# A two-layer hybrid decoder trunk: order of the small work in start and mixers

**Profiler page.** The page is one execution under the profiler, slowest core; times in us unless marked ns, Lnnn a source line. Parts: engine busy times, 40 slices in busy tenths (PEclk is TensorE's granted clock), DMA queues, the critical chain, the costliest instruction groups (busy, mean ns, idle before and its releaser), DMA issues.

```text
span 1915.2 us, 30597 instructions
## 1 busy us (share of the span) xinstructions
PE 1852.3 (97%) x9956; PEld 1565.6 (82%) x9956; DVE 1537.7 (80%) x1986; ACT 1207.2 (63%) x1589; POOL 44.0 (2%) x58
## 2 busy tenths in 40 slices
PE   4999999999999999999999999999999999999996
PEld 3889887799997798877788888888888888888885
DVE  6688767655456776665899999999999999999997
ACT  2545444454445445444687787878878788787884
POOL 3000000000000000000300000000000000000000
PEclk9999999999999999999999999999999999999998
DMA  9887776566665676757599999999999999999992
GB/s 294 264 243 230 234 238 222 156 192 180 196 187 163 200 221 179 219 181 246 175 395 394 363 384 342 394 371 363 378 348 388 373 359 378 353 388 371 351 380 106
DMA packets 327016, 545.87 MB, mean 285 GB/s; under 512 B 20836, under 2 KB 138026, under 8 KB 326938
## 3 DMA queue, kind: packets, MB, share of 16 engines
q1 hardware_dynamic: 318354, 534.85, 81.3%
q0 software_dynamic: 2528, 7.34, 1.2%
q10 hardware_dynamic: 6056, 2.66, 0.5%
HBM read 542.63 MB, written 2.15 MB: 284 GB/s over the span
## 4 chain that ended last, share of the span: by engine, by line
PE 86%; DVE 8%; ACT 3%; issue 2%; DMA 1%; SPq 0%; DVEq 0%; ACTq 0%
PE ps L1296 26%; PE ps L1298 26%; PE ps L1297 26%; DVE w_lo L1921 2%; PE ps L1538 2%; DVE mod L1931 2%; PE ps L1676 1%; PE ps L1493 1%; ACT w_hi L1031 1%; PE ps L1513 1%; DMA raw<-in_w_mod 1%; ACT prob L1091 1%; DVE merged L2068 1%; PE ps L1500 0%; DVE lifted L2065 0%
## 5 line engine op out<-in xcount | busy, mean ns | idle before, releaser
L2191 DVE TENSOR_TENSOR e_lo<-e_raw,e_hi 128x1024 fp32r<-128x1024 f32 x672 | 788.2, 1222 | 28.4 <-ACT e_hi L1179 9.9
L1179 ACT ACTIVATE e_hi<-e_raw 128x1024 fp32r<-128x1024 f32 x672 | 701.7, 1062 | 141.8 <-PE ps L1298 141.8
L1296 PE MATMUL ps<-e_hi,xg_hi 128*128 128x512 f32 x896 | 353.8, 395 | 1.1 <-issue 0.6
L1298 PE MATMUL ps<-e_hi,xg_lo 128*128 128x512 f32 x896 | 349.4, 390 | 0.0
L1297 PE MATMUL ps<-e_lo,xg_hi 128*128 128x512 f32 x896 | 348.6, 389 | 0.0
L1921 DVE TENSOR_TENSOR w_lo<-raw,w_hi 128x1024 fp32r<-128x1024 f32 x184 | 219.5, 1199 | 101.9 <-ACT w_hi L1031 99.6
L1296 PE MATMUL ps<-ht_hi,w_hi 128*128 128x256 f32 x864 | 249.3, 289 | 7.7 <-ACT vals L1067 4.7
L1298 PE MATMUL ps<-ht_hi,w_lo 128*128 128x256 f32 x864 | 245.0, 284 | 0.0
L1297 PE MATMUL ps<-ht_lo,w_hi 128*128 128x256 f32 x864 | 245.0, 284 | 0.0
L1031 ACT ACTIVATE w_hi<-raw 128x1024 fp32r<-128x1024 f32 x184 | 189.0, 1036 | 77.1 <-PE ps L1298 53.5
L1298 PEld LDWEIGHTS ps<-e_hi,xg_lo 128*128 128x128 f32 x896 | 168.1, 188 | 36.0
(11 more groups left out here) (261 smaller groups left out, 2323.8 us busy)
## 6 DMA issues: line engine op xcount, KB each, us to landing
e_raw<-in_w_exp_gate SPq DMA_DIRECT2D x224, 512.0 KB, 5.5
e_raw<-in_w_exp_up SPq DMA_DIRECT2D x224, 512.0 KB, 6.0
e_raw<-in_w_exp_down SPq DMA_DIRECT2D x224, 512.0 KB, 5.5
raw<-in_w_in SPq DMA_DIRECT2D x136, 512.0 KB, 5.0
raw<-in_w_mod SPq DMA_DIRECT2D x96, 512.0 KB, 5.0
raw<-in_w_ff_gate SPq DMA_DIRECT2D x22, 512.0 KB, 4.6
raw<-in_w_ff_up SPq DMA_DIRECT2D x22, 512.0 KB, 4.2
raw<-in_w_ff_down SPq DMA_DIRECT2D x22, 512.0 KB, 4.4
```

Source lines behind the costliest of these rows:

```text
L1179: A(e_hi[:, hl, :], e_raw[:, slot, :], copy).then_inc(e_high, 1)
L1296: mm(dst, lhs[0], rhs[0], start=start, stop=False)
L1298: return mm(dst, lhs[1], rhs[0], start=False, stop=stop)
L2191: TT(e_lo[:, k % HE, :], e_raw[:, k % RE, :], e_hi[:, k % HE, :].bitcast(F32), ALU.subtract)\
```

**Timings so far.**

- median of 3 runs: 1919.12 us (1917.49 to 1920.71)
- the profiled execution: time, span: 1916.95 us, 1915.2 us
- granted clock of TensorE, mean: 0.995
- busy: PE, DVE, ACT, POOL: 97%, 80%, 63%, 2%
- DMA: 545.87 MB, mean 285 GB/s
- chain that ended last: PE 86%, DVE 8%, ACT 3%, issue 2%, DMA 1%

**Reference program.**

```python
for l in range(DEPTH):                     # DEPTH = 2
    mod = silu(c) @ w_mod[l] + b_mod[l]    # (1, 6*1024)
    sh1, sc1, g1, sh2, sc2, g2 = split(mod)
    h = rms_norm(x, norm_mix_g[l]) * (1.0 + sc1) + sh1
    x = x + g1 * hybrid_mixer(h, ...)      # A: 4 heads differential, B: 3x6 dilated, C: 6 forgetting
    h = rms_norm(x, norm_ffn_g[l]) * (1.0 + sc2) + sh2
    x = x + g2 * (swiglu(h) if l == 0 else moe_swiglu(h))   # 8 experts, top 2
return rms_norm(x, final_norm_g)

# in hybrid_mixer
proj = h @ w_in                            # q, k, v of all branches, forget logits, gates
oa = rms_norm(diff_attention(...), subln_g) * (1.0 - lam_init)
merged = gate_a * (oa @ w_br_a) + gate_b * (ob @ w_br_b) + gate_c * (oc @ w_br_c)
return merged @ w_out
```

**Modification.** In the mixers' list:

- norm_out of two tasks of A moves from behind turn_probs of the next task to behind the weighing of the task after that, ahead of its finish.
- turn_out is put four tasks behind instead of three, and the last ones are spread over one more unit.
- In tasks 0 to 7 units of w_mod are placed only behind turn_probs.
- After a group of products that uses both PSUM banks, the next qk product starts with bank 0.

In the start stage:

- 13 loads of small parameters move from ScalarE's queue, where they were issued behind the squares, to GpSimd's, behind the first column sums; three of four loads of gains move there too.
- VectorE takes three units of w_mod between the Newton steps of the first norm, and does the scales behind all units.
- TensorE takes the first column sums ahead of the transposes of x.

```diff
         ops += [("weigh", None, dict(t=t))]
+        if t in (3, 5, 7, 9):
+            ops += [("norm_out", None, dict(t=t - 3))]
         if t:
             ops += [("finish", None, dict(t=t - 1))]
-        ops += f[:cut] + [("turn_out", None, dict(t=t - 3))] * (t > 2) + [("turn_probs", None, dict(t=t))]
-        if t in (2, 4, 6, 8):
-            ops += [("norm_out", None, dict(t=t - 2))]
+        ops += f[:cut] + [("turn_out", None, dict(t=t - 4))] * (t > 3) + [("turn_probs", None, dict(t=t))]
         ops += f[cut:] + [("values", None, dict(t=t))]
     final = merge(2, 0) + merge(2, 1)
-    ops += [("turn_out", None, dict(t=17))] + final[:1] + [("turn_out", None, dict(t=18)), ("finish", None, dict(t=19))]
+    ops += [("turn_out", None, dict(t=16))] + final[:1] + [("turn_out", None, dict(t=17)), ("finish", None, dict(t=19))]
+    ops += final[1:2] + [("turn_out", None, dict(t=18))]
+    final = final[1:]
     ops += final[1:2] + [("turn_out", None, dict(t=19))] + final[2:]
...
         t = o[2]["t"] if o[0] == "scores" else t
+        if o[0] == "turn_probs" and t < 8:
+            places[t] = []
...
                     self.bank = [self.bank[0] + 1, self.bank[1] + 1]
+                    self.qk_turn = 0
...
# GpSimd (loads: the list that ScalarE had)
             with nc.allow_non_contiguous_dma(reason="gains as columns"):
-                for n, g_ in enumerate((norm_mix_g[0], norm_ffn_g[0], norm_mix_g[1], norm_ffn_g[1])):
-                    pool.dma_start(gcol[:, n, :], g_.rearrange("(kb p) -> p kb", p=P)).then_inc(gcol_landed, 16)
+                pool.dma_start(gcol[:, 0, :], norm_mix_g[0].rearrange("(kb p) -> p kb", p=P)).then_inc(gcol_landed, 16)
             pool.wait_ge(col_sums, 2)
+            with nc.allow_non_contiguous_dma(reason="a few small parameters"):
+                for dst, src in loads:
+                    pool.dma_start(dst, src).then_inc(consts_landed, 16)
             mod_begin(1, 0, 2)
...
+                for n, g_ in ((1, norm_ffn_g[0]), (2, norm_mix_g[1]), (3, norm_ffn_g[1])):
+                    pool.dma_start(gcol[:, n, :], g_.rearrange("(kb p) -> p kb", p=P)).then_inc(gcol_late, 16)
...
# ScalarE, behind the squares
-            with nc.allow_non_contiguous_dma(reason="a few small parameters"):
-                for dst, src in loads:
-                    act.dma_start(dst, src).then_inc(consts_landed, 16)
...
# TensorE
+            sum_columns(0, 0)
             turn_x(0)
-            sum_columns(0, 0)
...
# VectorE, newton (three steps)
-                for _ in range(3):
+                for k in range(3):
+                    if k < len(between):
+                        use(between[k])
                     step(TT(t, y, y, ALU.mult))
...
# VectorE, start
-            norm_factors(0)
-            for u in units[6:12]:
+            norm_factors(0, units[6:9])
+            for u in units[9:]:
                 use(u)
             scales(0)
-            for u in units[12:]:
-                use(u)
```

More of the change, by code:

```diff
@@ L582, in trunk @@
         gcol_landed = sem("gcol_landed")
+        gcol_late = sem("gcol_late")
         gate_mm = sem("gate_mm")
@@ L849, in _ @@
             g = nc.gpsimd
+            loads = [
+                (subg[:, 0, :], subln_g[0].partition_broadcast(P)),
+                (subg[:, 1, :], subln_g[1].partition_broadcast(P)),
+                (bf[:, 0, :], b_forget[0].partition_broadcast(P)),
+                (bf[:, 1, :], b_forget[1].partition_broadcast(P)),
+                (wf[:, 0], w_in[0, :, FC:GC].rearrange("(kb p) n -> p kb n", p=P)),
+            ]
+            loads += [(lamv[:, l, k, :], v[l].partition_broadcast(P))
+                      for l in range(DEPTH) for k, v in enumerate((lam_q1, lam_k1, lam_q2, lam_k2))]
             g.memset(rel[:], 0.0).then_inc(rel_cleared, 1)
@@ L874, in _ @@
             with nc.allow_non_contiguous_dma(reason="gains as columns"):
-                for n, g_ in enumerate((norm_mix_g[0], norm_ffn_g[0], norm_mix_g[1], norm_ffn_g[1])):
-                    pool.dma_start(gcol[:, n, :], g_.rearrange("(kb p) -> p kb", p=P)).then_inc(gcol_landed, 16)
+                pool.dma_start(gcol[:, 0, :], norm_mix_g[0].rearrange("(kb p) -> p kb", p=P)).then_inc(gcol_landed, 16)
             pool.wait_ge(col_sums, 2)
+            with nc.allow_non_contiguous_dma(reason="a few small parameters"):
+                for dst, src in loads:
+                    pool.dma_start(dst, src).then_inc(consts_landed, 16)
             mod_begin(1, 0, 2)
-            with nc.allow_non_contiguous_dma(reason="two narrow matrices"):
+            with nc.allow_non_contiguous_dma(reason="gains as columns, two narrow matrices"):
+                for n, g_ in ((1, norm_ffn_g[0]), (2, norm_mix_g[1]), (3, norm_ffn_g[1])):
+                    pool.dma_start(gcol[:, n, :], g_.rearrange("(kb p) -> p kb", p=P)).then_inc(gcol_late, 16)
                 pool.dma_start(wf[:, 1], w_in[1, :, FC:GC].rearrange("(kb p) n -> p kb n", p=P))\
@@ L988, in _ @@
             bias_loads = [(rel[:, 0:N_BIAS], rel_bias), (buck[:], buckets), (block_sb[:], blocked)]
[L989 to L997, removed]
             with nc.allow_non_contiguous_dma(reason="one small vector"):
@@ L1850, in step, with norm_factors @@
                 dve.wait_ge(dve_step, count[0])
-            def norm_factors(n):
+            def norm_factors(n, between=()):
                 y, h, t = [stat[:, c:c + NT] for c in (RS, SQ, TMP)]
@@ L1857, in norm_factors @@
                 step(STT(h, h, 0.5 * EPS, stat[:, SQ + NT:SQ + 2 * NT], ALU.add, ALU.add))
-                newton(y, h, t)
+                newton(y, h, t, between)
                 if n == 3:
@@ L1866, in norm_factors, with newton @@
                     TS(diag[:, i, :], ident[:], stat[:, RS + i:RS + i + 1], None, ALU.mult).then_inc(diag_made, 1)
-            def newton(y, h, t):
+            def newton(y, h, t, between=()):
                 step(TS(y.bitcast(I32), h.bitcast(I32), -0.5, float(0x5F3759DF - (1 << 22)) - 2.0 ** 31, ALU.mult, ALU.add))
-                for _ in range(3):
+                for k in range(3):
+                    if k < len(between):
+                        use(between[k])
                     step(TT(t, y, y, ALU.mult))
@@ L1877, in scales @@
             def scales(n):
-                dve.wait_ge(gcol_landed, 16 * 2 * DEPTH)
+                if n:
+                    dve.wait_ge(gcol_late, 16 * (2 * DEPTH - 1))
+                else:
+                    dve.wait_ge(gcol_landed, 16)
                 dve.wait_ge(col_sums, 2 * n + 1)
```

**Predicted.** TensorE, busy for 97% of the span, was taken as the bound, so only its gaps could be won: 1919.1 - 2.5 (start) - 1.5 (mixers) = 1915.1 us, with a range of 1911.0 to 1919.3 us.

**Outcome.** The edit cost 0.6% of the run time.

| | before | changed |
|---|---|---|
| median | 1917.09 us (6 runs) | 1928.47 us (1925.12 to 1931.65, 6 runs) |
| profiled execution: time, span | 1916.95, 1915.2 us | 1926.15, 1924.4 us |
| granted clock of TensorE, mean | 0.995 | 0.993 |

The ratio is 1.006 with a 95% interval of 1.0048 to 1.0073: the kernel became slower by 9 to 14 us. The two profiled executions are 9.2 us apart, and the traces explain that pair.

The account below looks back on a forecast made before the run.

Parts of the forecast that it names:

- The start stage: Before the first product: small loads moved behind the column sums let both landings come about 2 us earlier; -2.5 us.
- the 11.8% of ScalarE's queue: Start: its share of the DMA engines over 60 us, about 7 us of all sixteen, mostly small loads issued while w_mod streams.
- The reason given for the limit: Start stage: VectorE's own sums forbid much more than landings about 2 us earlier.
- The bank of the first qk product: Mixers: a qk product beginning in bank 0 needs only the first copy, saving about a third of 4.7 us, 1.5 us.
- The weighing: Mixers: norm_out and sums of w_mod moved behind it may save 1 us of turn_probs' four waits, 3.3 us.
- The crowd of sums and the late turn: Mixers: w_mod units crowding behind turn_probs lengthen w_lo waits, and task 13's turn_out stands just ahead of its reader; +1 us.
- The strongest way to the other side: Mixers: w_mod units delay scores' bias and low parts, late turns stall lifts; 6 us lost, 1922.6 us; slower by over 0.2%: 0.08.

**Why the prediction was wrong.**

The forecast was 1915.1 us, 4 us faster; measured was 1928.47 us against 1917.09, slower by 0.5 to 0.7%. The main cause is the new place of the w_mod sums in tasks 0 to 7, and within them in tasks 3 and 5, where it put one more sum of 1.2 us ahead of the weighing that TensorE waits for. With these places alone in the kernel before, it took 1926.33 us, a ratio of 1.0042 (1.0026 to 1.0059); with them alone undone in the changed kernel, the ratio fell from 1.006 to 1.0006; and with them undone in tasks 3 and 5 only, to 1.0011.

- **The start stage, -2.5 us by landings 2 us earlier: right in sign and nearly in size, in part by luck.** With the whole list of the mixers put back and the start left as changed, the kernel took 1914.95 us, ratio 0.9987 (0.9977 to 0.9997), about 2 us faster. The stream did get ahead, by more than forecast: the second unit of w_in was ready for ScalarE at 35.82 us instead of 41.44. How much of that the loads gave and how much VectorE's new order of sums is not shown. That most of the 11.8% of ScalarE's queue lay in the small loads was wrong: it fell to 7.2%. The reason given for the limit was wrong too. It isn't VectorE's sums (they ended at 35.4 us) but 16 filler matmuls of TensorE, 7.03 us from 32.41, with the column sums behind them at 39.28. Of the 2.2 us that the changed kernel was ahead at the first scores in the profiled pair, 1.0 came from the earlier first matmul; the other 1.2 lie behind it, where the granted clock had been 0.50 (1.2 GHz) from 41 to 47.6 us before and was 1.00 after. No step of the forecast had that part.
- **The bank of the first qk product, -1.5 us off the waits for vals: void.** The step assumed that some qk product began in the second bank behind a group. None did: in both layers' lists every operation keeps its bank, and with the start and this edit alone the waits for vals were 4.7 us, as before. The question that would have shown it is how many qk products stand ahead of each group.
- **The weighing, -1 us off four waits for prob: the step that failed.** It said that norm_out and the sums of w_mod, moved behind the weighing, would shorten TensorE's waits for the weighed probabilities. VectorE doesn't meet a unit at its place in the list: it takes units up to two products ahead, and sums that follow such a unit come along. Placed behind the product that follows turn_probs, the sums of tasks 3 and 5 are drawn to the v product ahead of the weighing, so two sums of 1.2 us stood ahead of the weighing instead of one in task 5, and one instead of none in task 3. TensorE's waits for prob went from 3.3 to 10.5 us. Part of that isn't new: the waits for vals, 4.7 us before, were gone, and TensorE came earlier to the wait behind them. With norm_out put back alone 3.7 us of them returned and those for prob were 8.7 us.
- **What no step had: the clock.** In the changed kernel waits of 2.07, 3.15 and 3.16 us for prob were followed by stretches of 3.4 us at a granted clock of 0.50. Task 5 of layer 0, less its waits, took 11.95 us with such a fall and 10.80 without, task 5 of layer 1 12.08 and 10.80; task 3, with the same wait of 2.07 us in both layers, 11.95 with a fall and 10.45 without. Each fall thus cost 1.1 to 1.5 us, about as much as the sum of w_mod that lengthened the wait.
- **The crowd of sums and the late turn, +1 us: right in kind, much too small.** In task 7 units of w_mod crowded the ring and the low part of a unit of w_in stood behind norm_out; ScalarE waited 4.3 us for the next unit of w_in, and tasks 7 and 8 lost 3.0 us over both layers. The turn of task 13 just ahead of its product lost 2.7 us: a wait of 1.63 us in task 17 of each layer, partly given back in task 18 of layer 0. With turn_out three tasks behind that wait was gone, but the kernel took 1939.08 us, since norm_out had not ended when TensorE came to the turn (waits of 4.59 and 5.8 us). The late norm can't be made without the late turn; the late turn with the early norm took 1927.97 us.
- **The strongest way to the other side**, sums that delay scores and low parts for 6 us and 1922.6 us in all, named the right actor but not where it strikes.

With norm_out moved back alone the kernel took 1927.97 us, ratio 1.005 (1.0034 to 1.0067): norm_out's place is not the main cause. The traces explain the 9.2 us of the profiled pair; the slower executions had a lower clock (0.990 at 1931.65 us against 0.993 at 1926.15), but which waits it fell behind in them stays open. Without the moved sums, the late norm and turn together still cost about 0.19% (ratio 1.0006 against 0.9987). A later norm with the turn of task 13 alone put back was not tried, nor were fewer fillers in the start.

**What to carry to other kernels.**

Where an engine works ahead of a shared list, the place of an item in the list is not where it runs: write out the order in which each engine meets the work, and count what stands ahead of the step that others wait for. A wait won at one place is worth only what the next wait on the same engine leaves of it: here 3.7 us of waits for vals won nothing that the times show. And when a norm or a sum is moved later, look for the first reader behind it: here the turn had to move too, and then stood in front of its own reader.

**What the runs showed of the hardware.**

TensorE's granted clock can fall behind waits that look harmless. It fell from 1.00 to 0.50 behind single waits of 2.07 us (task 3, layer 0), 2.67 us (task 7, with the sums placed as before) and 3.15 us (task 5), in stretches of 3.4 us, and didn't fall behind the same 2.07 us in layer 1 nor behind 1.42 us. TensorE had been busy for all of 5 us at 1.00 ahead of each of these waits but that of 1.42 us, ahead of which it had waited 1.02 us more.

The length of the wait alone doesn't decide. With norm_out put back alone, a wait of 3.05 us in task 5 of layer 1 left the clock at 1.00; with the new places of the sums alone in the kernel before, the same task waited 3.04 us and then ran for 6.8 us at 0.50. Ahead of both waits TensorE had been busy for all of 5 us at 1.00. Less the waits the task took 10.65 and 13.18 us. And in the first of the two kernels the clock fell at 166.3 us behind a wait of only 1.01 us, after TensorE had been busy from 153 to 163.3 us at 1.00. The stretches behind the two long waits, in that order (the granted clock is the third figure from the end):

```profile
669.70:673.00 3.30, 3.29 (x28) 3.29 (x29) 3.08 (x6) 1.33 (x2) 0.00 (x0) 1.00 0.83 260
```

```profile
668.40:675.00 6.60, 5.72 (x27) 5.72 (x28) 3.88 (x9) 1.33 (x2) 0.00 (x0) 0.50 0.98 281
```

So one kernel can lose different amounts in two executions, and the runs show it: in the main the slower executions are those with the lower mean clock. In the changed kernel it was 0.993 at 1925.12 and 1926.15 us, 0.991 at 1931.01 and 0.990 at 1931.65 us; in 13 executions of the kernel before, 0.995 or 0.996 at 1915.54 to 1916.47 us and 0.992 at 1919.69 to 1920.78 us. It isn't the whole spread: with the sums of tasks 3 and 5 placed as before, the slowest execution, 1923.26 us, had 0.995.

The Trainium skill, "TensorE: Matmul & The Clock Gate", Part 1, section "What's actually happening", says that activity releases the throttle and that the point of a transition differs from run to run. The traces agree as to the second: the mean clock of one kernel differs between executions, from 0.992 to 0.996 in the kernel before.
